# Casting six of sixteen MLP weight blocks from DRAM to DRAM in a fused decoder block

**Trace summary.** One profiled execution on the slowest core, in us unless ns is written; L12 is line 12 of the kernel. 1 busy time (PEld: TensorE's weight loads), 2 busy tenths in 40 slices (PEclk: granted clock), 3 DMA queues, 4 the chain that ended last, 5 costly groups with the idle time before them and its releaser, 6 DMA issues.

```text
span 1640.0 us, 25151 instructions; the slowest of 8 cores (1627.1 to 1640.0 us)
## 1 busy us (share of the span) xinstructions
PE 1499.7 (91%) x6824; PEld 665.3 (41%) x6824; DVE 1143.0 (70%) x1662; ACT 899.2 (55%) x1459; POOL 190.3 (12%) x355
## 2 busy tenths in 40 slices
PE   4737799899999999999999999999999999998996
PEld 1313344344444444444444444444444444443442
DVE  4496488556896579945898469955799468955435
ACT  3883495237862488425874278624884268622212
POOL 1130022000310012000220003100120002100000
PEclk9878899899999999999999999999999999999998
DMA  9991999987444473446534373445534453323441
GB/s 197 207 226 38 235 242 221 246 241 257 146 142 155 159 242 119 143 178 192 186 117 173 129 261 119 150 165 170 216 135 149 153 205 123 142 97 143 166 154 77
DMA packets 44343, 279.54 MB, mean 170 GB/s; under 512 B 5040, under 2 KB 5040, under 8 KB 17840
## 3 DMA queue, kind: packets, MB, share of 16 engines
q1 hardware_dynamic: 40320, 250.68, 44.0%
q0 software_dynamic: 3888, 27.26, 10.6%
HBM read 261.15 MB, written 44.04 MB: 186 GB/s over the span
## 4 chain that ended last, share of the span: by engine, by line
PE 72%; DMA 9%; DVE 7%; issue 6%; ACT 4%; another core or an unknown queue 1%; DVEq 1%; SPq 0%; POOL 0%; ACTq 0%; POOLq 0%
PE bank L653 43%; PE bank L599 20%; PE bank L627 7%; DMA s_mring<-ws 4%; DMA s_fring<-wf 3%; DMA ws<-s_fring 2%; DVE s_ybf L780 1%; DVE s_rt L780 1%; DVE s_nAF L808 1%; DVE s_x L893 1%; PE bank L608 1%; DVE s_ssum L813 1%; PE bank L609 1%; ACT s_z L659 1%
## 5 line engine op out<-in xcount | busy, mean ns | idle before, releaser
L653 PE MATMUL bank<-s_z,s_fring 128*128 128x512 bf16 x2048 | 458.9, 380 | 14.1 <-DVE s_x L893 9.6
L653 PE MATMUL bank<-s_hTb,s_fring 128*128 128x512 bf16 x2048 | 461.5, 380 | 1.1 <-DVE s_rt L780 1.1
L599 PE MATMUL bank<-s_hTa,s_mring 128*128 128x512 bf16 x1664 | 386.2, 383 | 31.3 <-DMA s_mring<-ws 11.5
L653 PEld LDWEIGHTS bank<-s_z,s_fring 128*128 128x128 bf16 x2048 | 199.9, 98 | 258.7 <-issue 22.2
L653 PEld LDWEIGHTS bank<-s_hTb,s_fring 128*128 128x128 bf16 x2048 | 200.1, 98 | 244.7 <-issue 5.6
L659 ACT ACTIVATE s_z<-s_rt 128x512 bf16<-128x512 f32 x256 | 157.4, 628 | 253.0 <-DVE s_rt L780 253.0
L599 PEld LDWEIGHTS bank<-s_hTa,s_mring 128*128 128x128 bf16 x1664 | 162.5, 98 | 236.3 <-issue 48.2
L893 DVE TENSOR_TENSOR s_x<-bank,s_x 128x512 f32<-128x512 f32 x256 | 174.5, 686 | 118.4 <-PE bank L653 118.0
L780 DVE SCALAR_TENSOR_TENSOR s_rt<-bank,s_nB 128x512 f32<-128x512 f32 x256 | 171.7, 686 | 87.4 <-PE bank L653 84.0
L659 ACT ACTIVATE s_sq<-s_x 128x512 f32<-128x512 f32 x168 | 104.1, 628 | 190.4 <-DVE s_x L875 106.2
L780 DVE SCALAR_TENSOR_TENSOR s_acc<-s_xh,s_pv,s_acc 128x512 f32<-128x512 f32 x186 | 150.5, 809 | 68.6 <-ACT s_acc L659 54.6
(11 more groups left out here) (89 smaller groups left out, 1168.9 us busy)
## 6 DMA issues: line engine op xcount, KB each, us to landing
s_fring<-ws SPq DMA_DIRECT2D x112, 1024.0 KB, 5.6
s_mring<-ws SPq DMA_DIRECT2D x47, 1024.0 KB, 6.7
s_mring<-ws SPq DMA_DIRECT2D x28, 768.0 KB, 5.0
s_fring<-wf POOLq DMA_DIRECT2D x20, 1024.0 KB, 17.0
ws<-s_fring SPq DMA_DIRECT2D x20, 1024.0 KB, 26.3
s_x<-x SPq DMA_DIRECT2D x32, 512.0 KB, 8.0
y<-s_x SPq DMA_DIRECT2D x32, 512.0 KB, 4.7
s_mring<-wf POOLq DMA_DIRECT2D x3, 1024.0 KB, 18.6
```

What stands on the lines that cost most here:

```text
L599: mm = e.matmul(bank_of(c, pos)[:], lhsT=wv[:, k, k0:k0 + 128], rhs=hTa[:, k, :], start=(k == 0), stop=(k == 7))
L653: mm = e.matmul(bank[:], lhsT=wv[:, k, f0:f0 + 128], rhs=rhs, start=(k == 0), stop=(k == 7))
```

**Timings so far.**

| | us |
|---|---|
| time, median of 3 runs | 1645.99 (1641.42 to 1646.6) |
| time of the profiled execution | 1641.74 |
| its span, slowest core (core 5) | 1640.0 |
| TensorE matmul busy | 1499.7 (91%) |
| VectorE busy | 1143.0 (70%) |
| ScalarE busy | 899.2 (55%) |
| GpSimd busy | 190.3 (12%) |
| SyncE's DMA queue, share of 16 engines | 44.0% |
| GpSimd's DMA queue, share of 16 engines | 10.6% |

**Computes.**

```python
h = rmsnorm(x, norm_mix_g[l])
u = jnp.einsum('bsd,dc->bsc', h, w_in[l])
gate_b, gate_c, v, x_r, g = jnp.split(u, split_pts, axis=-1)
y_conv = gate_b * causal_dwconv(gate_c * v, conv_w[l])
xr = causal_dwconv(x_r, rnn_conv_w[l]) + rnn_conv_b[l]
y_rnn = rg_lru(xr, w_a[l], b_a[l], w_x[l], b_x[l], lru_lambda[l])
y_rnn = y_rnn * jax.nn.gelu(g)
y = jnp.concatenate([rmsnorm(y_conv, g_norm_conv[l]),
                     rmsnorm(y_rnn, g_norm_rnn[l])], axis=-1)
x = x + jnp.einsum('bsc,cd->bsd', y, w_out[l])
h = rmsnorm(x, norm_mlp_g[l])
z = jnp.square(jax.nn.relu(jnp.einsum('bsd,df->bsf', h, w_mlp_in[l])))
x = x + jnp.einsum('bsf,fd->bsd', z, w_mlp_out[l])
...
return rmsnorm(x, final_norm_g)
```

**Change tried.**

`NCAST` is 10. The MLP's blocks 0 to 9 are cast into SBUF and stored as before. Blocks 10 to 15 get a step `castD` each, at planned times 104.00 to 104.25 us: GpSimd's queue casts from `wf` to `ws` directly, after the cast of w_out's last block has landed (`d_mc[10]`). Chunk 0 loads these six blocks with `ldW` steps 1 us after the times at which their casts stood before. The list also loses the `ldM` steps of chunk 0, which issued nothing.

```diff
+NCAST = 10
...
-    ('castW', 0): (84.99, 139.60, 144.80, 149.99, 162.85, 175.32, 187.88, 202.60, 214.19, 225.98, 236.81, 243.95,
-        250.88, 258.03, 282.46, 294.58),
+    ('castW', 0): (84.99, 139.60, 144.80, 149.99, 162.85, 175.32, 187.88, 202.60, 214.19, 225.98),
+    ('castD', 0): (104.00, 104.05, 104.10, 104.15, 104.20, 104.25),
+    ('ldW', 0): (237.81, 244.95, 251.88, 259.03, 283.46, 295.58),
...
-    ('keepW', 0): (110.41, 152.49, 158.85, 165.20, 177.91, 190.62, 203.33, 215.25, 224.78, 239.87, 248.61, 264.50,
-        274.03, 280.39, 305.01, 314.54),
+    ('keepW', 0): (110.41, 152.49, 158.85, 165.20, 177.91, 190.62, 203.33, 215.25, 224.78, 239.87),
...
-def tiles_of(kind):
+def tiles_of(kind, c=None):
+    if kind == "castD" or kind == "ldW" and c == 0:
+        return range(NCAST, 16)
...
-            if (kind, c) in START or kind == "ldW" and c == 0:
+            if (kind, c) in START or c == 0 and kind in ("ldM", "ldW"):
...
-            if n < 16:
+            if n < NCAST:
                 return d_fc[slot], 16 * (n // NMLP + 1)
-            return d_fr[slot], 16 * len(range(16 + (slot - 16) % NMLP, n + 1, NMLP))
+            return d_fr[slot], 16 * len([m for m in range(NCAST, n + 1) if m % NMLP == slot])
...
-                    if n < 16 + NMLP:
+                    if n < NCAST + NMLP:
                         e.wait_ge(d_kept[NMIXB + n - NMLP], 16)
...
+                    elif kind == "castD":
+
+                        e.wait_ge(d_mc[NMIXB - 1], 16)
+                        e.dma_start(out=ws_d[NMIXB + i], in_=wf_d[NMIXB + i]).then_inc(d_kept[NMIXB + i], 16)
```

More of the change, by code:

```diff
@@ L314, in program_order @@
     for (kind, c), whens in START.items():
-        plan += [(when, kind, c, i) for i, when in zip(tiles_of(kind), whens)]
+        plan += [(when, kind, c, i) for i, when in zip(tiles_of(kind, c), whens)]
     for kind, whens in STEADY.items():
         for c in range(NC):
-            if (kind, c) in START or kind == "ldW" and c == 0:
+            if (kind, c) in START or c == 0 and kind in ("ldM", "ldW"):
                 continue
```

**Effect.** Change in run time: +1.4%.

| | before | after |
|---|---|---|
| time, median | 1645.22 us (1641.42 to 1646.6, 4 runs) | 1667.82 us (1656.55 to 1679.91, 4 runs) |
| ratio to before, 95% interval | | 1.0145, 1.0097 to 1.0194 |
| the kernel after again, later, median | 1645.53 us (12 runs) | 1657.73 us (3 runs) |
| ratio of that, 95% interval | | 1.0069, 1.0046 to 1.0092 |

The account below looks back on a forecast made before the run. The prediction took DMA, with one hole in it, to bound the first 360 us. From 1646 us it took 11 us of relief and added 3 us of cost, giving 1638 us, range 1627 to 1649 us.

Parts of the forecast that it names:

- The missing list steps issue nothing: In the step list: the load steps it lacks issued nothing, so only the change's second half can act.
- Relief late in the first 360 us, about 11 us: From 302 to 342 us: TensorE loses less time to idling and a lower clock; about 11 us recoverable.
- The place of the hole: DMA engines 2% busy from 122 to 142 us, 23% to 162 us; stores and loads burst from 154 us.
- a cast costs 6.6 us a block: On GpSimd's queue, all engines: 6.6 us per block cast; six make 40 us, begun at 118 to 122, ending near 162.
- +3 us: Cost after 154 us: casts overlap the burst, and the load already costing 11.5 us comes 2 to 4 us later.
- The way to the other side: DRAM-to-DRAM casts at half rate last until 200 us, delaying casts and mixer loads; about 1656 us; slower given 0.14.

**Why the prediction was wrong.**

The forecast was 1638 us and faster; measured were 1667.82 us against 1645.22 us, and 1657.73 us against 1645.53 us the second time.

- **The missing list steps issue nothing:** right, the kernels have 25151 instructions each.
- **Relief late in the first 360 us, about 11 us:** right (the forecast's own terms add up to 11 to 12 us). A version that has the six loads but not the casts took 1633.78 us against 1644.78 us, 11.0 us less, and TensorE's loss from 302 to 342 us vanished after the change too.
- **The place of the hole:** right. DMA stood idle from 122 us, and the burst of stores and loads began at 151 to 156 us.
- **The step that failed: "a cast costs 6.6 us a block", so six cost 40 us and end near 162 us.** The 6.6 us were read from casts from DRAM into SBUF. A cast from DRAM to DRAM took about 10 us: with nothing beside it on core 0, from 134 to 150 us, the queue moved 103 to 111 GB/s, and a block of 1.05 MB at that rate takes 9.4 to 10.2 us. With six such casts added to the kernel before, GpSimd's queue took 61 us more of DMA time, 10.2 us each. Six of them, issued at 119 to 121 us, landed at 184 us, 33 us into the burst and not 8.
- **The term that followed from it, "+3 us":** it measured 24.3 us, with the six casts alone added to the kernel before (1669.11 us against 1644.78). The forecast had the first mixer loads 2 to 4 us later. The first two mixer loads of chunk 1, needed at once by TensorE, took 34.3 and 61.7 us on core 0 instead of 6.3 and 29.3 us, and TensorE's waits for mixer loads there rose from 4.6 to 30.0 us. On core 5, from which the forecast was read, they landed 22 and 17 us later (31.5 and 54.4 us against 9.7 and 37.8).
- **The way to the other side** (casts at half the rate, lasting to 200 us, 1656 us) was the mechanism that happened, at a rate of two thirds and to 184 us. That its 1656 us lies so near the 1657.73 us measured is in part luck, as its rate was too low and its end too late. It deserved more than 0.14: the only price that the forecast had was for another kind of transfer.

The main cause of the outcome is this collision of the six casts with the first mixer loads: -11.0 us of relief + 24.3 us for the casts = +13.3 us, against +12.2 us measured for the whole. With four casts, at 10 us each the 40 us of DMA that the forecast gave to six, the kernel took 1641.76 us against 1645.53 us, and on two cores TensorE's waits for mixer loads were only 3.5 and 4.8 us longer than before, so a collision of the forecast's length costs about what the forecast said. The other 10 us of the first median come from two of its four executions, in which two neighbouring cores went at a granted clock of 0.81 for about 165 us after the stall; that did not recur, and its cause stays open. The Trainium skill, page "TensorE: Matmul & The Clock Gate", section "Part 1: The HAM clock gate (the "warmup" mystery)", tells of a limit that takes a whole die to 13/16 (0.81) of the clock. The level agrees with the 0.81 here, the extent does not: two cores of a die had it, and the other two did not.

Why a cast from DRAM to DRAM is slower was only argued. It reads 2.10 MB and writes 1.05 MB of DRAM for each block, while a cast into SBUF only reads there. The three prices of this kernel stand as the bytes of DRAM: 3.3 us for a store or a load of a bf16 block (1.05 MB), 6.6 us for a cast into SBUF (2.10 MB), 9.4 to 10.2 us for a cast from DRAM to DRAM (3.15 MB), some 310 to 335 GB/s in each. The first two could be read from the kernel before, and their ratio would have given about 10 us. The two kinds of cast read and write the same bytes in all, so a price by all the bytes an engine moves does not fit. The Trainium skill, page "DMA: Bandwidth & Descriptors", section "Where 436 GB/s comes from", gives DRAM bandwidth of about 358 GB/s for each core; by an estimate from the rates above, three times 103 to 111 GB/s is 309 to 333 GB/s. The trace stays 6% or more below the page's figure, and no run here separates a limit of DRAM from others.

**What to carry to other kernels.**

Work put into an idle stretch of DMA is free only until the stretch ends: compare its end, at a price read from transfers of the same kind (same source, same destination), with the moment of the next transfer that somebody waits for. Where only another kind's price is at hand, give the price a wide range, since the cost beyond the end was steep here: four casts won 4 us and six lost 12. Counting the bytes that a transfer reads and writes in DRAM would have been a better first guess here than counting blocks. A relief and a cost of one change can be measured by themselves, each in a kernel that has only that half, and here they added up to within about 1 us.

**What the runs showed of the hardware.**

- Casting a block of 1.05 MB (written) from DRAM to DRAM took about 10 us on 16 DMA engines with eight cores doing the same (103 to 111 GB/s written; 61 us of the queue for six), against an estimated 6.6 us from DRAM into SBUF and 3.3 us for a bf16 store or load under load.
- The casts to contiguous DRAM were cut into 48 packets a block, and into 144 with the destination's rows padded (3312 packets on the queue, 3888 when padded, 3024 without these casts). The padding brought a load beside them in 13 us sooner (21.1 against 34.3 us), and left the kernel's time where it was (1656.45 against 1657.73 us).
- Two neighbouring cores went at a granted clock of 0.81 for some 165 us, while the other two cores of their die stayed at 0.98 to 1.00 from 230 us on.
